# Gate columns of an input projection as eight float32 products in four column groups

## What was changed

`w_gates` is widened from 24 to 32 columns (`GW`), cleared, loaded, and multiplied by the gains of the norm on VectorE. The products take it and `h_res` as float32, in place of the split weights and `u_hi`, `u_lo`: eight in place of 24. Contraction tile k goes to the array's column group k mod 4, and so to partitions 32 (k mod 4) and on of the bank; each group sums two tiles. The four partial sums are added where the result is turned: the identity as the moving operand is replaced by `fold`, four stacked 24-column identities. ScalarE copies 128 rows of the bank in place of 24, and no longer rounds the gate weights. Since the products read `h_res`, the first writes into `raw_qkv` and VectorE's step on the mean square wait for them. The loads behind the first slabs wait for the clearing of `w_gates`.

```diff
-        w_gates = pre("w_gates", [P, KT, 24])
-        wg_hi, wg_lo = [pre(f"w_gates_{n}", [P, KT, 24], F32R) for n in ("hi", "lo")]
+        w_gates = pre("w_gates", [P, KT, GW])
+        fold = pre("fold_groups", [P, 24])
...
         def norm_dve(dve, n):
             if n == 0:
+                dve.wait_ge(sem("setup_ps"), 1)
+                for x, name in enumerate(("gate_taken", "branch_taken", "merged")):
+
+                    dve.memset(rawq[x][:, 0:3], 0.0).then_inc(sem(name), 1)
                 dve.wait_ge(sem("norm_sq"), 1)
...
+            sp.wait_ge(sem("setup_dve"), 1)
...
-                ("ld_small", ident[:], dram["ident"]), ("ld_small", w_gates[:], dram["w_gates"]),
+                ("ld_small", ident[:], dram["ident"]), ("ld_small", w_gates[:, :, 0:24], dram["w_gates"]),
...
                 def gates0():
-                    pe.wait_ge(sem("gate_w"), 2)
+                    pe.wait_ge(sem("gate_w"), 1)
                     for k in range(KT):
-                        for w, x in ((wg_hi, u_hi), (wg_hi, u_lo), (wg_lo, u_hi)):
-                            mm = pe.matmul(bA[0:24, :], w[:, k, :], x[:, k, :],
-                                           start=k == 0 and w is wg_hi and x is u_hi,
-                                           stop=k == KT - 1 and w is wg_lo)
+                        group = slice(GW * (k % NT), GW * (k % NT) + GW)
+                        mm = pe.matmul(bA[group, :], w_gates[:, k, :], h_res[:, k, :], start=k < NT, stop=k >= KT - NT)
                     mm.then_inc(sem("setup_ps"), 1)
 
                 def gates0t():
                     pe.wait_ge(sem("gate_row"), 1)
                     for n in range(NT):
-                        mm = pe.transpose(bB[:, 24 * n:24 * n + 24], g_row[0:24, n * P:(n + 1) * P], ident[0:24, 0:24])
+                        mm = pe.matmul(bB[:, 24 * n:24 * n + 24], g_row[:, n * P:(n + 1) * P], fold[:], start=True,
+                                       stop=True)
                     mm.then_inc(sem("setup_ps"), 1)
...
-            act.wait_ge(sem("ld_small"), 80)
-            act.copy(wg_hi[:], w_gates[:]).then_inc(sem("gate_w"), 1)
...
-                    act.copy(g_row[0:24, :], bA[0:24, :]).then_inc(sem("gate_row"), 1)
+                    act.copy(g_row[:], bA[:]).then_inc(sem("gate_row"), 1)
...
             dve.memset(ones[:], 1.0)
+            dve.memset(w_gates[:], 0.0)
...
-            dve.wait_ge(sem("gate_w"), 1)
-            dve.tensor_tensor(wg_lo[:], w_gates[:], wg_hi[:].bitcast(F32), ALU.subtract).then_inc(sem("gate_w"), 1)
-            for n, name in enumerate(("gate_taken", "branch_taken", "merged")):
-
-                dve.memset(rawq[n][:, 0:3], 0.0).then_inc(sem(name), 1)
+            step(dve.tensor_tensor(fold[:], ident[:, 0:24], ident[:, GW:GW + 24], ALU.add))
+            step(dve.tensor_tensor(fold[:], fold[:], ident[:, 2 * GW:2 * GW + 24], ALU.add))
+            dve.tensor_tensor(fold[:], fold[:], ident[:, 3 * GW:3 * GW + 24], ALU.add)
+            dve.tensor_tensor(w_gates[:], w_gates[:], gains[:, 0, :].unsqueeze(2).to_broadcast([P, KT, GW]), ALU.mult)\
+                .then_inc(sem("gate_w"), 1)
```

More of the change, by code:

```diff
@@ L43 @@
 AHEAD, SPREAD = 4, 6
+GW = 32
 AHEAD2 = 4
```

## What the kernel has to compute

```
def rmsnorm(x, g):
    xf = x.astype(jnp.float32)
    y = xf * lax.rsqrt(jnp.mean(xf * xf, axis=-1, keepdims=True) + EPS)
    return (y * g.astype(jnp.float32)).astype(x.dtype)
...
        u = rmsnorm(x, norm_mix_g[l])
        proj = u @ w_in[l]
        (gq, gk, gv, gz, ga, gb, fq, fk, fv, ff, gate_a, gate_b) = jnp.split(proj, split_idx, axis=-1)
...
        beta = jax.nn.sigmoid(gb.astype(f32)).transpose(0, 2, 1)
        g = (-jnp.exp(gdn_a_log[l].astype(f32))
             * jax.nn.softplus(ga.astype(f32) + gdn_dt_bias[l].astype(f32))).transpose(0, 2, 1)
...
        log_f = jax.nn.log_sigmoid(ff.astype(f32) + fox_f_bias[l].astype(f32)).transpose(0, 2, 1)
```

## Baseline

| | before |
|---|---|
| median of three runs | 1964.97 us |
| the profiled execution | 1964.55 us |
| span of its trace | 1962.8 us |
| TensorE busy | 1918.7 us (98%) |
| VectorE busy | 939.1 us (48%) |
| GpSimd busy | 914.5 us (47%) |
| ScalarE busy | 686.3 us (35%) |
| TensorE in the chain of waits | 88% |
| granted TensorE clock, mean | 0.996 of full |

### One profiled run, no edit

The page is one execution under the profiler, slowest core; times in us unless marked ns, Lnnn a source line. Parts: engine busy times, 40 slices in busy tenths (PEclk is TensorE's granted clock), DMA queues, the critical chain, the costliest instruction groups (busy, mean ns, idle before and its releaser), DMA issues.

```text
span 1962.8 us, 27161 instructions
## 1 busy us (share of the span) xinstructions
PE 1918.7 (98%) x9893; PEld 1569.9 (80%) x9893; DVE 939.1 (48%) x1642; ACT 686.3 (35%) x1379; POOL 914.5 (47%) x695
## 2 busy tenths in 40 slices
PE   7899999999999999999999999999999999999997
PEld 5788878888788888888888877778788888888886
DVE  4777777777652222121212467778522235244143
ACT  4344333443332234232324445545422332222122
POOL 3444345443444465444445533434345556555455
PEclk9999999999999999999999999999999999999999
DMA  5122111221223342333332322112133323323232
GB/s 195 56 86 85 64 64 43 85 85 64 65 77 106 129 143 97 97 97 97 96 97 97 118 76 75 64 64 65 64 141 104 100 86 97 108 86 101 92 97 75
DMA packets 53046, 178.55 MB, mean 91 GB/s; under 512 B 6704, under 2 KB 7664, under 8 KB 52720
## 3 DMA queue, kind: packets, MB, share of 16 engines
q1 hardware_dynamic: 52480, 174.95, 27.1%
q10 hardware_dynamic: 496, 2.65, 0.4%
HBM read 173.35 MB, written 4.23 MB: 90 GB/s over the span
## 4 chain that ended last, share of the span: by engine, by line
PE 88%; DVE 8%; ACT 2%; issue 2%; DMA 0%; POOL 0%; DVEq 0%; POOLq 0%; ACTq 0%; SPq 0%
PE bank L287 26%; PE bank L289 25%; PE bank L288 25%; PE bank L1507 2%; PE bank L1501 2%; PE bank L1518 1%; PE bank L1697 1%; PE bank L1684 1%; PE bank L992 1%; DVE att_neg_max L1251 1%; ACT slab_hi L269 1%; PE bank L963 1%; PE bank L977 0%; DVE block_rows L2076 0%; PE bank L937 0%
## 5 line engine op out<-in xcount | busy, mean ns | idle before, releaser
L276 POOL TENSOR_TENSOR slab_lo<-slab_raw,slab_hi 128x512 fp32r<-128x512 f32 x604 | 818.2, 1380 | 954.8 <-ACT slab_hi L269 954.7
L287 PE MATMUL bank<-u_hi,slab_hi 128*128 128x512 f32 x1584 | 653.8, 413 | 14.1 <-POOL slab_lo L276 13.5
L289 PE MATMUL bank<-u_hi,slab_lo 128*128 128x512 f32 x1584 | 620.3, 392 | 0.0
L288 PE MATMUL bank<-u_lo,slab_hi 128*128 128x512 f32 x1584 | 618.6, 391 | 0.0
L269 ACT CAST slab_hi<-slab_raw 128x1024 fp32r<-128x1024 f32 x302 | 313.9, 1045 | 219.6 <-PE bank L289 218.5
L287 PEld LDWEIGHTS bank<-u_hi,slab_hi 128*128 128x128 f32 x1584 | 298.6, 189 | 76.4 <-issue 18.2
L289 PEld LDWEIGHTS bank<-u_hi,slab_lo 128*128 128x128 f32 x1584 | 297.9, 188 | 64.1
L288 PEld LDWEIGHTS bank<-u_lo,slab_hi 128*128 128x128 f32 x1584 | 299.1, 189 | 55.2 <-issue 1.9
L287 PE MATMUL bank<-hidden_hi,slab_hi 128*128 128x512 f32 x432 | 168.4, 390 | 0.3
L288 PE MATMUL bank<-hidden_lo,slab_hi 128*128 128x512 f32 x432 | 168.1, 389 | 0.0
L289 PE MATMUL bank<-hidden_hi,slab_lo 128*128 128x512 f32 x432 | 168.1, 389 | 0.0
(11 more groups left out here) (353 smaller groups left out, 2581.0 us busy)
## 6 DMA issues: line engine op xcount, KB each, us to landing
slab_raw<-slabs SPq DMA_DIRECT2D x302, 512.0 KB, 3.5
g_and_cum_rows<-row_store SPq DMA_DIRECT2D x7, 512.0 KB, 6.4
residual<-x_t SPq DMA_DIRECT2D x2, 1024.0 KB, 7.0
x_tok<-x SPq DMA_DIRECT2D x1, 2048.0 KB, 12.9
residual<-x_t SPq DMA_DIRECT2D x1, 2048.0 KB, 9.1
residual_store<-residual SPq DMA_DIRECT2D x1, 2048.0 KB, 9.8
residual<-residual_store ACTq DMA_DIRECT2D x1, 2048.0 KB, 9.1
out_t<-residual SPq DMA_DIRECT2D x8, 256.0 KB, 2.1
```

The lines of the kernel that those rows point to most:

```text
L276: ins = pool.tensor_tensor(w_lo[s][:, ks, :], raw[s][:, ks, :], w_hi[s][:, ks, :].bitcast(F32), ALU.subtract)
L287: pe.matmul(bank, w_hi[s][:, k, :], x_hi[:, k, :], start=first, stop=False)
L288: pe.matmul(bank, w_hi[s][:, k, :], x_lo[:, k, :], start=False, stop=False)
L289: mm = pe.matmul(bank, w_lo[s][:, k, :], x_hi[:, k, :], start=False, stop=last)
```

## Timing with the edit

Change in run time: -0.18%.

| | before | after |
|---|---|---|
| median | 1964.26 us (19 runs, 1962.90 to 1966.25) | 1960.50 us (19 runs, 1959.71 to 1962.38) |
| span of the trace | 1962.8 us | 1959.1 us |
| TensorE busy | 1918.7 us | 1915.5 us |
| from the start of the gate products to the next slab product | 5.52 us | 1.86 us |
| from the start of the turn to the next slab product | 0.36 us | 0.81 us |

The ratio is 0.9982, with a 95% interval from 0.9976 to 0.9988: 3.5 us less, between 2.4 and 4.7. The three runs of before that stand ahead of the prediction lie 0.7 us above the median of the 19. The fastest of each, 1962.90 and 1959.71 us, are 3.2 us apart.

What follows compares the result with a forecast made beforehand. TensorE was taken to bound the kernel: 5.5 us of old products less 3.9 us of new ones and 0.3 us for folding and mode changes saves 1.3 us. Forecast 1963.3 us, range 1961.2 to 1966.0.

Steps and rivals of the forecast that it cites:

- TensorE sets the time there: At the first round's gate columns TensorE runs back to back, busy 98% of the span, so the sum is its time.
- The new weights were ready in time: Off TensorE's path, the widened float32 gate weights should be ready before 23 us.
- The old products cost 5.5 us: On TensorE, the 24 removed gate products of 512 columns took 5.5 us, from 23.02 to 28.54 us.
- one record of a 512-column float32 product 0.43 us: From the score product: two records take 0.87 us, 0.43 each; eight gate products one after another would take 6.9 us.
- Issue is in order: In the gate products, second records hold back the next group: nine steps of 0.43 us, 3.9 us; likelier, two to one.
- the other theory: In the gate products, all four column groups run at once: 1.7 us; the less likely, at two to one.
- The folding costs 0.2 us more than the transposes: At the turn of the result, folding adds four records to the transposes' 0.36 us, estimated at 0.2 us.
- changes of array mode perhaps as much: On TensorE, changes of array mode cost perhaps as much as the folding's extra 0.2 us.
- The mean square slips from 25.4 to 27.3 us: Off the path, the mean square waits for the gate products: written about 27.3, not 25.36 us; needed only in slab 2.
- The 1.3 us of the sum: Total saving on TensorE around the gate products: 5.5 - 3.9 - 0.3 = 1.3 us.
- Four groups at once: The case of all four column groups running together in the gate products: 3.5 us saved; less likely, at two to one.

## Afterwards

### Why the prediction failed

The main cause of the measured outcome, 3.5 us less (1964.26 to 1960.50 us in the medians), is that four column groups of the array run at once: eight float32 products, 16 records, took 1.86 us where 24 split products had taken 5.52. (A float32 product of two operands stands as two records in the trace, a split product as one; every time here runs from the first start to the start of the next slab product.) With the same eight products all in one group they took 6.99 us and the kernel 1968.06 us, more than before the change; in two groups they took 3.55 us.

Point by point:

- *TensorE sets the time there, so the sum is its time.* Right. The saving on TensorE was 3.1 to 3.2 us and the kernel gained 3.5 (2.4 to 4.7). The new weights were ready in time, too: the gate products start at 22.78 us without a wait.
- *The old products cost 5.5 us, one record of a 512-column float32 product 0.43 us.* Right: rounds of 0.43 us are what the trace after shows, and 16 of them make the 6.99 us of one group.
- *Issue is in order, and the second record of a product holds back the next group, so that the eight products take 3.9 us; held likelier by two to one.* This is the step that failed. They took 1.86 us, close to the 1.7 of the other theory, that all four groups run at once. The choice was made from products that were there before: 16 records of 64 columns, in turn in two quadrants of the array, take the same 0.68 us as eight in one quadrant. That doubling of rate comes out of both theories but for one step in nine, as only two quadrants take part: it could not carry odds of two to one. The same trace, looked at more closely, tells them apart. The windows view of the products in two quadrants, TensorE alone, whose (x) counts the records that run in a window:

```profile
core 0: us, PE busy (x), PEclk, DMA share, GB/s
90.48:90.56 0.08, 0.08 (x2) 1.00 0.00 0
90.56:90.64 0.08, 0.08 (x4) 1.00 0.00 0
```

and of those in one quadrant:

```profile
105.77:105.85 0.08, 0.08 (x1) 1.00 1.15 410
105.85:105.93 0.08, 0.08 (x2) 1.00 0.86 333
```

If the second record of the first product held back the other quadrant, the first record would run alone in the first window of both. There are two from the start: the quadrants ran at once. With the two products of each group one behind the other in the program they still took 1.87 us, where in-order issue would have needed some 4.3 (five steps of 0.87).
- *The folding costs 0.2 us more than the transposes, changes of array mode perhaps as much.* The folding cost 0.45 us more: eight records with 128-row weights in 0.81 us against 0.36 for four transposes of 24 rows. Changes of mode cost some 0.1 us on either side of the gate products: 0.32 us from the slab product ahead to the first gate record and 0.34 from the first slab product behind to the next, where 0.23 is usual. The sum set 0.3 us for both terms, which were 0.4 as stated and about 0.6 as measured.
- *The forecast was 1963.3 us.* The 1.3 us of the sum, off 1964.97, give 1963.7, and no step of it accounts for the other 0.4. That is small beside the 2.0 us of the step above.
- *The mean square slips from 25.4 to 27.3 us, without harm.* There was no harm, and no slip: with the products done by 24.6 us it waited for ScalarE's squares as before, and was written at 24.81, where it was written at 25.36 before.
- *The range began at 1961.2 us.* Four groups at once gave 1961.5 from the three runs of before, so that the range held that case with 0.3 us to spare. Those three runs lay 0.7 us above the median of the later 19, and the traces differ by another 0.5 to 0.6 us beside the 3.1 to 3.2: an earlier rise of the clock, which is scatter, and a shorter wait of TensorE for a copy of ScalarE later on (0.29 against 0.58 us).

The Trainium skill's page "TensorE: Matmul & The Clock Gate", section "Measured speedup vs the span model", gives 2.38 times for three column tiles at once. Here four groups gave 6.99 / 1.86 = 3.8 times, and two 2.0. By the section "The mechanism" of the same page of the Trainium skill, products start and end strictly in program order. The run with the two products of each group one behind the other doesn't bear this out for float32 products of two records in different groups: its 16 records took 1.87 us, four to a round of 0.43. There the measurement decides. The Trainium skill's page "TensorEngine Tiling (Array Packing)", section "Key Properties", has it that different tiles can execute loads and products in parallel. The trace agrees: the load side has four loads to each round of 0.43 us, and TensorE four products.

### What to carry to other kernels

A product of 24 output columns took TensorE as long as one of 128 (0.23 us each here). Where output columns are few, the contraction can be spread over four column groups of 32 and the partial sums folded in a transpose that is needed anyway. A float32 product then costs a quarter of what it costs in one group, here less than the split products that it replaces (1.86 against 5.52 us). Without the groups it costs more (6.99 us). When two theories fit the duration of a row equally, it gives no odds: look inside it, at the start of each record, where they differ (two records against one in the first 0.08 us here), or let the range hold both with room for the scatter of the baseline.

### What the runs showed of the hardware that was not expected

- The order in which the program issues products to the groups made no difference: 1.87 us in the order 0, 0, 1, 1, 2, 2, 3, 3, and 1.86 in the order 0, 1, 2, 3, 0, 1, 2, 3.
- A stretch of about 3.4 us at the lower clock level (granted clock 0.51 between 49.0 and 52.5 us) came behind TensorE's first waits on VectorE, in all of the four kernels with float32 gate products, and not in the profiled run of the kernel before. Whether it costs anything depends on where it falls: ahead of a wait it cost nothing (changed kernel), behind it 1.6 us (one and two groups). It accounts for 1.6 us of what the delays of 5.1 and 1.7 us on TensorE cost beyond themselves (7.6 and 3.6 us in the medians). The kernel before has a longer one elsewhere (granted clock 0.50 between 1410.5 and 1414.0 us, records of 0.63 us from 1409.5 to 1414.6), and the kernel with one group has one there too. It cost nothing either: in the changed kernel, at the full clock, TensorE waits there some 0.24 us for VectorE again and again, and its lead over the kernel before is 3.9 us on both sides of the stretch. Each was seen in one trace; whether each kernel's other runs have it in the same place stays open.
- A record of 512 columns took its group 0.43 us whether one, two or four groups were at work: 16 records took 6.99, 3.55 and 1.86 us.
